# A decoder trunk on one core: an expert's last tile turned between the halves of a down product, and x loaded in four pieces

### What does this kernel compute?

```python
def mamba2_mixer(x, w_in, ...):
    zxbcdt = x @ w_in
    z, xbc, dt = jnp.split(zxbcdt, [SSM_D_INNER, SSM_D_INNER + SSM_CONV_DIM], axis=-1)
    xbc = jax.nn.silu(causal_depthwise_conv(xbc, conv_w, conv_b))
    ...
    dt = jax.nn.softplus(dt.astype(jnp.float32) + dt_bias)
...
def swiglu(x, w_gate, w_up, w_down):
    return (jax.nn.silu(x @ w_gate) * (x @ w_up)) @ w_down
...
def moe_swiglu(x, w_router, b_router, w_gate, w_up, w_down):
    ...
    for e in range(N_EXPERTS):          # 8 experts, hidden width 2816
        out = out + gates[..., e:e + 1] * swiglu(x, w_gate[e], w_up[e], w_down[e])
```

### Which lines change?

In the expert loop the down product of the last but one chunk is cut in its two units: after the first, TensorE turns the last hidden tile and the next expert's rows, then does the second unit and the last down product. ScalarE and VectorE split the last tile after the fourth of six units of that step, and the next rows after the fifth; the first expert's rows are split ahead of the loop. At the start x is loaded, split and waited for in four pieces on semaphores of their own (so `hT_done` and `h_hi_done` are counted without their former offset of two), four weight units instead of two are requested ahead of the small tensors, and VectorE copies `dt_T` after two low parts instead of four.

```diff
@@ sync
-            sp.dma_start(x_T[:, 0:4, :], d["x_T"][:, 0:4, :]).then_inc(xt_in0, 16)
+            sp.dma_start(x_T[:, 0:2, :], d["x_T"][:, 0:2, :]).then_inc(xt_in0, 16)
             sp.dma_start(w_dt, d["w_dt"]).then_inc(wdt_in, 16)
-            sp.dma_start(x_T[:, 4:8, :], d["x_T"][:, 4:8, :]).then_inc(xt_in1, 16)
-            load(0, d["w_xbc"][0])
-            load(1, d["w_xbc"][1])
+            for j in range(1, 4):
+                sp.dma_start(x_T[:, 2 * j:2 * j + 2, :], d["x_T"][:, 2 * j:2 * j + 2, :]).then_inc(xt_in[j], 16)
+            for m in range(4):
+                load(m, d["w_xbc"][m])
             sp.dma_start(conv_wb[:], d["conv_wb"]).then_inc(small_in, 16)
...
-            for m in range(2, NM):
+            for m in range(4, NM):
@@ tensor
-            def turned(bank, n, w, halves):
+            def turned(bank, n, w, ready, at, per):
                 for k in range(KD):
-                    if k % 4 == 0:
-                        pe.wait_ge(hT_done, halves - 1 + k // 4)
+                    if k % per == 0:
+                        pe.wait_ge(ready, at + k // per)
...
-            turned(4, NH, (wdt_hi, wdt_lo), 2).then_inc(dt_mmT, 1)
+            turned(4, NH, (wdt_hi, wdt_lo), x_lo, 1, 2).then_inc(dt_mmT, 1)
...
-                def down_moe(s):
+                def down_moe(s, js=range(DN)):
                     pe.wait_ge(m_hT, i * NC + (s + 1))
-                    for j in range(DN):
+                    for j in js:
...
                     for j in range(ahead, GU):
                         gate_up_moe(s + 1, j)
-                    down_moe(s)
+                    if s < NC - 2:
+                        down_moe(s)
                     if s == 2:
                         slot_rows(i + 1)
+                down_moe(NC - 2, (0,))
                 hid_transpose_moe(NC - 1)
                 pe.wait_ge(x_e_ready, i + 1)
                 next_rows(i)
+                down_moe(NC - 2, (1,))
                 down_moe(NC - 1)
@@ scalar
-            act.wait_ge(xt_in0, 16)
-            A(h_hi[:, 0:4, :], x_T[:, 0:4, :], ACT.Copy).then_inc(h_hi_done, 1)
-            act.wait_ge(wdt_in, 16)
-            A(wdt_hi[:], w_dt, ACT.Copy).then_inc(small_hi, 1)
-            act.wait_ge(xt_in1, 16)
-            A(h_hi[:, 4:8, :], x_T[:, 4:8, :], ACT.Copy).then_inc(h_hi_done, 1)
+            for j in range(4):
+                act.wait_ge(xt_in[j], 16)
+                A(h_hi[:, 2 * j:2 * j + 2, :], x_T[:, 2 * j:2 * j + 2, :], ACT.Copy).then_inc(x_hi, 1)
+                if j == 0:
+                    act.wait_ge(wdt_in, 16)
+                    A(wdt_hi[:], w_dt, ACT.Copy).then_inc(small_hi, 1)
...
+            expert_rows_high(0)
             with act.Fori(0, n_items) as i:
...
-                expert_rows_high(i)
                 for r in range(EARLY, NPART):
                     high_moe(r)
...
                 for s in range(NC - 1):
...
                     high_moe(nxt[0])
                     hid_high_moe(s)
                     high_moe(nxt[1])
-                    for r in nxt[2:3]:
-                        high_moe(r)
+                    high_moe(nxt[2])
                     silu_moe(s + 1)
-                    for r in nxt[3:]:
-                        high_moe(r)
-                hid_high_moe(NC - 1)
+                    high_moe(nxt[3])
+                    if s == NC - 2:
+                        hid_high_moe(NC - 1)
+                    high_moe(nxt[4])
+                    if s == NC - 2:
+                        expert_rows_high(i + 1)
+                    high_moe(nxt[5])
@@ vector (in the expert loop the same reordering as on scalar, with low_moe, hid_low_moe and expert_rows_low)
-            for j in range(2):
-                dve.wait_ge(h_hi_done, j + 1)
-                k = slice(4 * j, 4 * j + 4)
-                TT(h_lo[:, k, :], x_T[:, k, :], h_hi[:, k, :].bitcast(F32), ALU.subtract).then_inc(hT_done, 1)
+            for j in range(4):
+                dve.wait_ge(x_hi, j + 1)
+                k = slice(2 * j, 2 * j + 2)
+                TT(h_lo[:, k, :], x_T[:, k, :], h_hi[:, k, :].bitcast(F32), ALU.subtract).then_inc(x_lo, 1)
...
-            for q in range(4):
-                low_first(q)
-            dve.wait_ge(small_in, 16 * NSMALL)
+            low_first(0)
+            low_first(1)
             dve.wait_ge(dt_mmT, 1)
             V.tensor_copy(dt_T[0:NH, :], ps[0:NH, 4, 0:SEQ]).then_inc(dt_T_ready, 1)
+            low_first(2)
+            low_first(3)
+            dve.wait_ge(small_in, 16 * NSMALL)
             dve.wait_ge(dt_mm, 1)
```

More of the change, by code:

```diff
@@ L234, in build_kernel @@
         raw_full = sems(" ".join(f"raw_full{n}" for n in range(NRAW)))
-        (x_in, xt_in0, xt_in1, small_in, wdt_in, wrt_in, gb_in, out_done) = sems(
-            "x_in xt_in0 xt_in1 small_in wdt_in wrt_in gb_in out_done")
+        (x_in, xt_in0, xt_in1, xt_in2, xt_in3, small_in, wdt_in, wrt_in, gb_in, out_done) = sems(
+            "x_in xt_in0 xt_in1 xt_in2 xt_in3 small_in wdt_in wrt_in gb_in out_done")
         (hi_done, lo_first, lo_done, parts_used, direct_used, consts) = sems(
             "hi_done lo_first lo_done parts_used direct_used consts")
-        (small_hi, small_lo, h_hi_done) = sems("small_hi small_lo h_hi_done")
+        (small_hi, small_lo, h_hi_done, x_hi, x_lo) = sems("small_hi small_lo h_hi_done x_hi x_lo")
+        xt_in = (xt_in0, xt_in1, xt_in2, xt_in3)
         dve_step, = sems("dve_step")
@@ L734, in gate_up @@
                 if s < NT and j % 2 == 0:
-                    pe.wait_ge(hT_done, 2 + 2 * s + j // 2 + 1)
+                    pe.wait_ge(hT_done, 2 * s + j // 2 + 1)
                 if t == 0:
@@ L789, in latents @@
                         if k % 4 == 0:
-                            pe.wait_ge(hT_done, 2 + 2 * NT + k // 4 + 1)
+                            pe.wait_ge(hT_done, 2 * NT + k // 4 + 1)
                     elif k == 0:
-                        pe.wait_ge(hT_done, 2 + 4 * NT)
+                        pe.wait_ge(hT_done, 4 * NT)
                     three(ps[:, 2 * t, 0:KVL + ROPE], rows_of(k, tok(t)), part(q, 0, KVL + ROPE), k == 0, k == KD - 1)
@@ L902, in _ @@
                 to_channel_major(t, 2)
-            turned(4, NE, (wrt_hi, wrt_lo), 2 + 6 * NT).then_inc(rt_mmT, 1)
+            turned(4, NE, (wrt_hi, wrt_lo), hT_done, 6 * NT - 1, 4).then_inc(rt_mmT, 1)
             pe.wait_ge(rt_T_ready, 1)
@@ L1286, in _ @@
                 for s in range(NC - 1):
-                    nxt = range(AT["gu", s + 1, 0] + NPART, min(AT["gu", s + 1, 0] + NPART + GU + DN, ITEM + EARLY))
+                    nxt = range(AT["gu", s + 1, 0] + NPART, AT["gu", s + 1, 0] + NPART + GU + DN)
                     high_moe(nxt[0])
@@ L1506, in h_low @@
                 for b in range(2):
-                    dve.wait_ge(h_hi_done, 2 + 2 * (ln * NT + t) + b + 1)
+                    dve.wait_ge(h_hi_done, 2 * (ln * NT + t) + b + 1)
                     k, c = slice(4 * b, 4 * b + 4), slice(t * P, (t + 1) * P)
@@ L1735, in _ @@
             slot_index(1)
+            expert_rows_low(0)
             with dve.Fori(0, n_items) as i:
@@ L1749, in hid_low_moe @@
                        hid_hi[:, s % 2, :, :].bitcast(F32), ALU.subtract).then_inc(m_hT, 1)
-                expert_rows_low(i)
                 for r in range(EARLY, NPART + 2):
@@ L1762, in _ @@
                     low_moe(nxt[1])
-                    for r in nxt[2:3]:
-                        low_moe(r)
+                    low_moe(nxt[2])
                     if s == 3:
@@ L1769, in _ @@
                     hidden_moe(s + 1)
-                    for r in nxt[3:]:
-                        low_moe(r)
-                hid_low_moe(NC - 1)
+                    low_moe(nxt[3])
+                    if s == NC - 2:
+                        hid_low_moe(NC - 1)
+                    low_moe(nxt[4])
+                    if s == NC - 2:
+                        expert_rows_low(i + 1)
+                    low_moe(nxt[5])
             for t in range(NT):
```

### What does the profiler show before the change?

One profiled execution on the slowest core, in us unless ns is written; L12 is line 12 of the kernel. 1 busy time (PEld: TensorE's weight loads), 2 busy tenths in 40 slices (PEclk: granted clock), 3 DMA queues, 4 the chain that ended last, 5 costly groups with the idle time before them and its releaser, 6 DMA issues.

```text
span 1377.6 us, 19851 instructions
## 1 busy us (share of the span) xinstructions
PE 1301.1 (94%) x6182; PEld 1053.4 (76%) x6182; DVE 1062.7 (77%) x1415; ACT 906.8 (66%) x1264; POOL 63.6 (5%) x94
## 2 busy tenths in 40 slices
PE   7999989999998899699999999999999999999995
PEld 7988867788886754578788788788787887887884
DVE  6975775555556153699899899899898998998997
ACT  5666853444443342288878888888888888888783
POOL 4000110000000000100000000000000000000000
PEclk9999999999999999799999999999999999999998
DMA  9643234565544132599999999999999999999992
GB/s 363 225 152 94 78 107 155 194 216 184 183 146 145 31 138 83 220 351 381 318 400 375 333 392 378 343 386 366 350 383 364 358 378 339 378 383 323 410 371 93
DMA packets 103439, 374.23 MB, mean 272 GB/s; under 512 B 12001, under 2 KB 12257, under 8 KB 102753
## 3 DMA queue, kind: packets, MB, share of 16 engines
q1 hardware_dynamic: 100224, 362.11, 71.2%
q0 software_dynamic: 3168, 11.54, 3.1%
HBM read 365.74 MB, written 7.86 MB: 271 GB/s over the span
## 4 chain that ended last, share of the span: by engine, by line
PE 86%; DVE 6%; ACT 4%; issue 2%; POOL 1%; DMA 1%; SPq 0%; POOLq 0%; DVEq 0%; ACTq 0%
PE ps L527 26%; PE ps L529 25%; PE ps L528 25%; PE ps L519 4%; PE ps L895 2%; PE ps L956 1%; ACT w_hi L1012 1%; DVE w_lo L1326 1%; ACT w_hi L1258 1%; ACT work L1069 1%; PE ps L863 1%; DMA raw<-w_xbc_dram 1%; POOL pow_out_t L458 0%; DVE h_lo L1509 0%; DVE bn L1485 0%
## 5 line engine op out<-in xcount | busy, mean ns | idle before, releaser
L1739 DVE TENSOR_TENSOR w_lo<-raw,w_hi 128x1024 fp32r<-128x1024 f32 x528 | 634.9, 1223 | 62.7 <-ACT w_hi L1258 50.0
L1258 ACT ACTIVATE w_hi<-raw 128x1024 fp32r<-128x1024 f32 x528 | 556.6, 1061 | 112.0 <-PE ps L529 107.4
L527 PE MATMUL ps<-w_hi,h_hi 128*128 128x512 f32 (+1 forms) x976 | 392.2, 402 | 7.8 <-DVE h_lo L1509 4.3
L529 PE MATMUL ps<-w_hi,h_lo 128*128 128x512 f32 (+1 forms) x976 | 381.7, 391 | 0.0
L528 PE MATMUL ps<-w_lo,h_hi 128*128 128x512 f32 (+1 forms) x976 | 380.0, 389 | 0.0
L527 PEld LDWEIGHTS ps<-w_hi,h_hi 128*128 128x128 f32 x976 | 184.3, 189 | 43.7 <-DVE h_lo L1509 3.8
L529 PEld LDWEIGHTS ps<-w_hi,h_lo 128*128 128x128 f32 x976 | 184.2, 189 | 39.8
L528 PEld LDWEIGHTS ps<-w_lo,h_hi 128*128 128x128 f32 x976 | 184.9, 189 | 35.2
L527 PE MATMUL ps<-w_hi,hid_hi 128*128 128x512 f32 x440 | 175.8, 400 | 17.2 <-DVE hid_lo L1748 14.9
L1012 ACT ACTIVATE w_hi<-raw 128x1024 fp32r<-128x1024 f32 (+1 forms) x134 | 138.1, 1044 | 61.5 <-PE ps L529 54.6
L529 PE MATMUL ps<-w_hi,hid_lo 128*128 128x512 f32 x440 | 174.0, 395 | 0.0
(11 more groups left out here) (289 smaller groups left out, 1200.2 us busy)
## 6 DMA issues: line engine op xcount, KB each, us to landing
raw<-w_moe_gu_dram SPq DMA_DIRECT2D x356, 512.0 KB, 5.6
raw<-w_moe_dn_dram SPq DMA_DIRECT2D x176, 512.0 KB, 5.7
raw<-w_ffn_gu_dram SPq DMA_DIRECT2D x44, 512.0 KB, 4.6
raw<-w_xbc_dram SPq DMA_DIRECT2D x24, 512.0 KB, 9.2
raw<-w_ffn_dn_dram SPq DMA_DIRECT2D x22, 512.0 KB, 4.7
raw<-w_z_dram SPq DMA_DIRECT2D x16, 512.0 KB, 4.3
raw<-w_out_dram SPq DMA_DIRECT2D x16, 512.0 KB, 3.5
ln_gb<-ln_gb_dram SPq DMA_DIRECT2D x4, 1024.0 KB, 8.0
```

The source lines that it names most:

```text
L527: mm(outp, a[0], b[0], start=first, stop=False)
L529: return mm(outp, a[1], b[0], start=False, stop=last)
L1258: A(w_hi[:, (S_MOE + r) % NPART, :], unit(R_MOE + r), ACT.Copy).then_inc(hi_done, 1)
L1739: TT(w_lo[:, (S_MOE + r) % NPART, :], unit(R_MOE + r), w_hi[:, (S_MOE + r) % NPART, :].bitcast(F32), ALU.subtract)\
```

### How fast was the old version?

| what | value |
|---|---|
| time, median of 3 runs | 1376.91 us (1375.6 to 1377.42) |
| profiled execution, its own time | 1379.39 us |
| its span | 1377.6 us |
| TensorE (PE) busy | 1301.1 us, 94% |
| VectorE (DVE) busy | 1062.7 us, 77% |
| ScalarE (ACT) busy | 906.8 us, 66% |
| share of PE in the chain that ended last | 86% |
| busy share of the DMA engines, 579.8 to 1362 us (the experts) | 0.97 at 360 GB/s |
| waits of ScalarE's weight copies for PE in that stage | 107.4 us, 318 times |
| ScalarE's first copy of x (half of it) | from 5.30 us, 1.06 us long, after a wait for the transfer |
| the low part of that half on VectorE | from 6.38 us, 1.23 us long |

### Did it help?

Run time went down by 1.2%.

The changed kernel takes 1362.88 us (median of 4 runs, 1360.26 to 1366.21) against 1377.16 us: 14.3 us less, a ratio of 0.988 with a 95% interval of 0.9855 to 0.9905. Its profiled execution took 1365.18 us, with a span of 1363.4 us. The forecast was 1362.8 us.

The account below looks back on a forecast made before the run. TensorE was taken as the limit in the experts' stage, more than half of the run. From 1376.9 us, 12.6 for the experts and 2.0 for the start gave 1362.3; with half a microsecond added, 1362.8, range 1360.0 to 1367.5.

Parts of the forecast that it names:

- the hole ahead of each expert's last down product: Experts' stage: TensorE idles 1.73 us waiting for hid_lo; eight such waits cost 13.8 us, new hole 0.15 us per expert.
- 12.6 us for the experts: Experts' stage: gain from turning the last tile after half the product before, 13.8 less 8 x 0.15 us.
- hid comes late for its turning: Each expert's end: hid is ready 0.09 us after the product's first half; with semaphore time, 0.15 us per expert.
- the next rows find room behind the last down product: Each expert's end: the next expert's rows are prepared there, where ScalarE and VectorE have room; no size of its own.
- The start, 2.0 us: Kernel's start: total gain taken from x in quarters and from copying dt ahead of the third low part, 2.0 us.
- the step by which x in quarters brings the first weight unit 1.1 us forward: Kernel's start: TensorE begins about 1.5 us sooner, but the first weight tile's low part limits the gain to 1.1 us.
- the first unit's low part to come at 11.8 us: Kernel's start: first weight tile's low part, begun at 10.53 with two taking 2.53 us, is ready only at 11.8.
- the hope that the clock would rise sooner: Kernel's start: TensorE's clock may rise sooner; given no size of its own within the 2.0 us taken there.
- the dt copy ahead: Kernel's start: copying dt ahead of the third low part removes most of the stop at 17.00, 0.46 us with issue time.
- The rival, that transfers cannot follow and VectorE delays the next expert, 1379 us: Experts' stage: transfers, 97% busy, cannot follow; VectorE's queue delays each next expert 2 us, giving 1379 us; slower had chance 0.02.

### Why was the prediction right, and where it missed?

**The main cause, the hole ahead of each expert's last down product: right, and slightly under-sized.** The forecast was that TensorE's wait for the last hidden tile's low part, eight times 1.73 us, falls away when the tile is turned after the first half of the product before. With the expert loop's part of the change alone the experts' stage (first expert product to the first product that sums the results) went from 782.16 to 767.86 us, 14.3 us shorter; with the whole change it was 767.58. In five traces with the old expert loop it was 781.88 to 782.16 us, so this is far outside its spread. The waits for that low part in the experts went from 14.9 us in nine to 0.9 in one. One expert's period, from one turning of the next rows to the next, went from 97.44 us (1062.31 to 1159.75 before) to 95.64 (1054.10 to 1149.74 after), so 1.80 us an expert and 14.4 us in eight.

**The term that was mis-sized: 12.6 us for the experts, measured 14.3.** The step took the hole at its recorded idle time, 13.8 us in eight. That idle time counts from the end of the turning before it, and matmuls overlap: the next product can start before that end (after the change the turning listed from 1149.74 to 1150.78 is followed by a product from 1150.53). By the starts, the product after the turned rows comes 2.76 us behind them before the change (1159.75 to 1162.51) and 0.79 us after it (1149.74 to 1150.53), so the hole was 1.97 us and not 1.73. Against it stand 0.14 us by which hid comes late for its turning (0.15 was forecast) and 0.06 between the two turnings (0.28 against 0.22): 1.77 us an expert by these rows, 1.80 by the periods.

**That the next rows find room behind the last down product: right, and worth more than a clause.** Moving their split is a condition of the gain. With the hidden tile turned early but the rows split at the next item's head, the experts' stage was 777.59 us: seven new waits, 8.1 us, behind a table load of 1.28 us that ScalarE makes ahead of the rows. Only 4.6 of the 14.3 us come without that move.

**The start, 2.0 us: the step by which x in quarters brings the first weight unit 1.1 us forward failed.** TensorE did start 2.1 us sooner, at 5.86. But the first product of the first weight unit began at 12.99 to 13.39 us in the four traces with x in quarters and at 12.81 to 13.74 in the four with two transfers (13.24 and 13.13 in the main pair), so nothing came forward. (The forecast's 12.9 is the start of the dt product's last matmul; the weight unit itself began 0.2 us behind it.) I took the first unit's low part to come at 11.8 us whatever the transfers of x did. With x in quarters the last piece was copied at 9.27 to 9.66 us, against 7.97 to 8.87 for the second half before, and the first weight unit behind it at 10.6 to 11.0 instead of 9.4 to 10.4. Part of that stands in the rows of SyncE, which makes one request after the other; before, and with the whole change:

```profile
1.69 0.42 SPq L332 DMA_DIRECT2D work<-x_T_dram  x1
2.15 1.00 SPq L323 DMA_DIRECT2D raw<-w_xbc_dram  x2
```

```profile
1.69 1.37 SPq L334 DMA_DIRECT2D work<-x_T_dram  x3
3.10 3.12 SPq L324 DMA_DIRECT2D raw<-w_xbc_dram  x4
```

The last piece of x is requested at 2.63 us instead of 1.69, and the first weight unit at 3.10 instead of 2.15. The copies came later by about as much, in the mean of four traces each: 9.49 against 8.41 us for the last piece, 10.85 against 9.91 for the weight unit. That fits, but no run changed the order of these requests, so the cause stays open; with only two weight units requested ahead of the small tensors the first was still requested at 3.11, and the piece was as late.

TensorE then had two holes, and the hope that the clock would rise sooner failed as well. In the changed kernel the matmuls were still 0.41 us apiece, the 1.2 GHz level, up to 17.7 us, where before they were at the 2.4 GHz level (0.28) from 14.0. In two other traces with x in quarters the fast level did come early, inside the dt product at 9.0 and 9.2 us, but TensorE then stood twice, for 1.37 and 1.47 us in one and 1.10 and 1.44 in the other, and the first weight unit ran at 0.41 us again, until 19.3 and 15.9 us.

**The other half of that step, the dt copy ahead: right about the stop, which was larger than the one row showed.** Two further traces with the old start have it at 1.62 and 2.86 us instead of 0.46. It was gone with the copy moved alone, which took 1377.83 us against 1380.73, ratio 0.998 (0.9962 to 0.9998). The start as a whole, alone, had the ratio 0.9986 (0.9966 to 1.0005): the 2.0 us of the forecast lie inside, and so does zero. What the start is worth is not settled by these runs: between a loss of 0.7 us and a gain of 4.7. It leans to a gain where runs of like mean granted clock are compared (0.986 and more), which takes out much of the clock's spread: medians of 1375.3 us (6 runs) against 1376.2 (6) for the whole new start, 1374.9 (6) against 1377.5 (8) for x in quarters without the dt copy, 1374.2 (2) against 1377.5 (8) for the dt copy alone. These groups are small and rough, and what x in quarters would gain by is not found in its trace.

**The rival, that transfers cannot follow and VectorE delays the next expert, 1379 us: it did not happen.** The stretches view of the changed kernel's experts' stage, with busy times of the engines, granted clock, DMA share and GB/s, and the longest of ScalarE's waits:

```profile
580.00:1348.00 768.00, 765.15 (x3443) 619.95 (x3444) 707.87 (x781) 631.23 (x754) 21.80 (x23) 1.00 0.98 367
```

```profile
ACT w_hi L1264 <- PE ps L531: 97.6, 296, 1.2
```

The share is 0.98 at 367 GB/s, against 0.97 at 360 before, and ScalarE's weight copies still wait for TensorE alone. Nor did VectorE's reordered queue hold the next expert up: its rows were split by 1153.72 us, 1.1 us ahead of their first product at 1154.82. A share near one did not mean that a transfer was late; the absence of a DMA among the releasers was the better witness.

That the total, 1362.8, fell on the measured 1362.88 is partly luck: the experts gave 1.7 us more than forecast, in the main pair's traces the start lost 1.3 us instead of gaining 2.0, and single runs of the changed kernel differ by 6 us.

### What carries over to other kernels?

Where an in-order engine must wait for a small tile that is split behind a queue of large copies, turn the tile inside the product before and put its split ahead of the copy that waits for that product's end; then follow the next small tile in the queue, or the hole moves there (4.6 of 14.3 us without the second move). An idle time in front of a pipelined matmul understates the hole, which is the distance between starts with the wait less the same distance without it. A first stage whose arrivals differ by a microsecond from run to run cannot be sized from one trace, and of a transfer that is split, the last piece and what is queued behind it count, not the first: here each further request moved those behind it back by 0.47 us.

### What did the runs show of the hardware?

The same code between the same marks (from the first product of the z projection to the first expert product, where no variant differs) took one of three lengths: 490.7 to 490.9, 494.9 to 495.0, or 495.7 to 495.8 us, and the length goes with TensorE's granted clock from 440 to 480 us. The stretches view, before and with the experts' part alone:

```profile
440.00:460.00 20.00, 15.11 (x86) 13.71 (x84) 9.26 (x27) 6.42 (x18) 1.38 (x2) 0.91 0.43 143
460.00:480.00 20.00, 18.37 (x72) 15.51 (x71) 0.00 (x0) 5.49 (x18) 0.00 (x0) 0.83 0.00 1
```

```profile
440.00:460.00 20.00, 14.81 (x90) 13.19 (x89) 11.17 (x29) 6.39 (x18) 2.44 (x3) 1.00 0.45 145
460.00:480.00 20.00, 18.14 (x86) 15.48 (x84) 0.00 (x0) 6.38 (x22) 0.00 (x0) 1.00 0.00 1
```

At 0.83, with levels of 1.2 and 2.4 GHz, TensorE spends about a third of those 20 us at the lower one; all three traces at 1.00 there have the short middle, the five at 0.83 a middle that is 4 to 5 us longer. TensorE waits in this part on attention's small steps at either clock (busy for 15.11 and 14.81 of the first 20 us here), so the same pauses sometimes cost a fall of the clock and sometimes not. That would be most of the 6 us between single runs of the changed kernel: the two runs at a mean granted clock of 0.986 took 1360.26 and 1360.57 us, those at 0.985 and 0.981 took 1365.18 and 1366.21. Only one of these four was profiled, so for the others the stretch is not shown. The Trainium skill, page "TensorE: Matmul & The Clock Gate", section "Part 1: The HAM clock gate", says that the number of matmuls at the slow level at a kernel's start differs between runs of one kernel; the traces show such a spread at 440 to 480 us too.
